# Delta and attention heads: the two lists that order the steps, written out anew for the whole segment

**Profile.** One profiled execution on the slowest core, in us unless ns is written; L12 is line 12 of the kernel. 1 busy time (PEld: TensorE's weight loads), 2 busy tenths in 40 slices (PEclk: granted clock), 3 DMA queues, 4 the chain that ended last, 5 costly groups with the idle time before them and its releaser, 6 DMA issues. The chain is left out here.

```text
span 1240.9 us, 18873 instructions; the slowest of 8 cores (1207.7 to 1240.9 us)
## 1 busy us (share of the span) xinstructions
PE 1068.2 (86%) x7503; PEld 986.5 (80%) x7503; DVE 508.4 (41%) x980; ACT 306.1 (25%) x760; POOL 310.5 (25%) x453
## 2 busy tenths in 40 slices
PE   5988999999899999989998997466788778787967
PEld 4787777989899999989998997355677667677867
DVE  4730245156767771212222222153555565542312
ACT  5610233101111111111310111334443454320101
POOL 3410111211111111111111111127456445640012
PEclk9998999999999999999999999678999999989989
DMA  7748311344534343444444343812022111135471
GB/s 199 180 115 212 89 45 38 98 100 119 125 114 115 107 105 99 121 123 127 117 112 116 118 124 97 251 58 70 8 65 64 28 54 56 28 82 156 115 276 39
DMA packets 86955, 132.28 MB, mean 107 GB/s; under 512 B 28700, under 2 KB 41540, under 8 KB 86740
## 3 DMA queue, kind: packets, MB, share of 16 engines
q1 hardware_dynamic: 78580, 117.16, 34.6%
q10 hardware_dynamic: 8288, 13.91, 3.4%
HBM read 113.34 MB, written 17.70 MB: 106 GB/s over the span
## 5 line engine op out<-in xcount | busy, mean ns | idle before, releaser
L519 PE MATMUL bank<-hH,wL 128*128 128x344 f32 (+1 forms) x960 | 314.4, 328 | 28.2 <-POOL wL L342 28.2
L520 PE MATMUL bank<-hL,wH 128*128 128x344 f32 (+1 forms) x960 | 312.5, 326 | 0.0
L521 PE MATMUL bank<-hH,wH 128*128 128x344 f32 (+1 forms) x960 | 310.4, 323 | 0.0
L342 POOL TENSOR_TENSOR wL<-region,wH 128x512 fp32r<-128x512 f32 x84 | 110.2, 1313 | 592.2 <-ACT wH L366 591.9
L519 PEld LDWEIGHTS bank<-hH,wL 128*128 128x128 f32 x960 | 183.8, 191 | 36.1 <-POOL wL L342 32.4
L520 PEld LDWEIGHTS bank<-hL,wH 128*128 128x128 f32 x960 | 183.8, 191 | 0.1
L521 PEld LDWEIGHTS bank<-hH,wH 128*128 128x128 f32 x960 | 183.6, 191 | 0.0
L542 PE MATMUL bank<-own,region 128*128 128x144 f32 (+1 forms) x1280 | 168.6, 292 | 12.0 <-DMA region<-in_w_in 11.1
L542 PEld LDWEIGHTS bank<-own,region 128*128 128x128 f32 x1280 | 164.4, 194 | 15.0 <-DMA region<-in_w_in 8.1
L653 DVE TENSOR_TENSOR region<-bank,inv_rms 128x344 f32<-128x344 f32 (+1 forms) x47 | 24.0, 518 | 318.5 <-PE bank L521 304.4
L366 ACT ACTIVATE wH<-region 128x512 fp32r<-128x512 f32 x84 | 52.7, 629 | 273.5 <-PE bank L521 191.8
(11 more groups left out here) (276 smaller groups left out, 1647.8 us busy)
## 6 DMA issues: line engine op xcount, KB each, us to landing
region<-in_w_in SPq DMA_DIRECT2D x244, 256.0 KB, 4.3
wide_scratch<-region ACTq DMA_DIRECT2D x16, 521.5 KB, 3.9
region<-in_x_T SPq DMA_DIRECT2D x16, 520.0 KB, 6.1
shared_yv<-in_w_out SPq DMA_DIRECT2D x10, 512.0 KB, 5.6
shared_yk<-in_w_out SPq DMA_DIRECT2D x10, 512.0 KB, 4.9
shared_decays<-sums_scratch SPq DMA_DIRECT2D x8, 576.0 KB, 4.3
shared_yk<-wide_scratch SPq DMA_DIRECT2D x8, 521.5 KB, 4.3
shared_yv<-wide_scratch SPq DMA_DIRECT2D x8, 521.5 KB, 4.8
```

The costliest lines, as they stand in the source:

```text
L342: pool.tensor_tensor(wL[m % 2][:, :, :], raw[slot(s * NCH + c)][:, :, :], wH[m % 2][:, :, :].bitcast(F32), ALU.subtract).then_inc(low_read ...
L519: pe.matmul(o, wL[m % 2][:, k, :], hH[:, kk, a:b], start=first, stop=False)
L520: pe.matmul(o, wH[m % 2][:, k, :], hL[:, kk, a:b], start=False, stop=False)
L521: last = pe.matmul(o, wH[m % 2][:, k, :], hH[:, kk, a:b], start=False, stop=end)
```

**Old kernel.**

| what | value |
|---|---|
| time, median of 3 runs | 1231.15 us |
| profiled execution, core 0 (slowest), span | 1240.9 us |
| its spans over the 8 cores | 1207.7 to 1240.9 us |
| PE (TensorE matmul) busy | 1068.2 us, 86% |
| PEld (weight load) busy | 986.5 us, 80% |
| DVE (VectorE) busy | 508.4 us, 41% |
| ACT (ScalarE) busy | 306.1 us, 25% |
| POOL (GpSimd) busy | 310.5 us, 25% |

**Computes.**

```python
def _dsa_block(qb, ..., slopes):                    # attention on the selected keys
    ...
    logits = jnp.einsum('bqhgd,bqshd->bqhgs', qb, k_sel).astype(jnp.float32) * (HEAD_DIM_A ** -0.5)
    logits = logits - slopes[None, None, :, :, None] * dist[:, :, None, None, :]
    logits = jnp.where(valid[:, :, None, None, :], logits, -jnp.inf)
    p = jax.nn.softmax(logits, axis=-1).astype(v_sel.dtype)
    return jnp.einsum('bqhgs,bqshd->bqhgd', p, v_sel)

def _gated_delta(q, k, v, g, beta, s0, chunk):      # delta rule, chunk by chunk
    ...
    a_mat = jnp.where(strict, jnp.einsum('bnhid,bnhjd->bnhij', kb, k) * decay, 0.0)
    m_mat = a_mat + jnp.eye(chunk, dtype=f32)
    sol = lax.linalg.triangular_solve(m_mat, rhs, left_side=True, lower=True, unit_diagonal=True)
    ...
    def step(s, inp):
        u_n, w_n, qg_n, qk_n, kd_n, gl_n = inp
        v_new = u_n - jnp.einsum('bhcd,bhde->bhce', w_n, s)
        o = jnp.einsum('bhcd,bhde->bhce', qg_n, s) + jnp.einsum('bhij,bhje->bhie', qk_n, v_new)
        s = s * jnp.exp(gl_n)[..., None, None] + jnp.einsum('bhcd,bhce->bhde', kd_n, v_new)
        return s, o

y = x + jnp.concatenate([o_a, o_b], axis=-1) @ w_out
```

**Change tried.** The program that built the two lists (a share of the segment for each part, and the steps of each part spread over its share by a weight) is taken out, and both lists are written out step by step. The set of steps is the same, and so is all that each step does.

```diff
-def weave(*lists):
-    placed = []
-    for n, (start, end, part) in enumerate(lists):
-        costs = [COST.get(step[0], 0.0) + 0.01 for step in part]
...
-ORDER = weave(
-    (0.078, 0.554, D_STEPS), (0.072, 0.892, E_STEPS), (0.634, 0.993, F_STEPS), (0.144, 0.613, N_STEPS), (0.000, 0.760, A_STEPS), (0.601, 0.981, U_STEPS), (0.080, 0.366, P_STEPS), (0.610, 0.610, [("D_mask", 2), ("D_mask", 3)]), (0.036, 0.150, steps("D_keys", 2)), (0.052, 0.802, O_STEPS))
-
-FIRST_ORDER = weave((0.0, 0.1, [("R_rows", 0)]), (0.0, 0.4, N_STEPS), (0.3, 0.6, V_STEPS), (0.4, 1.0, A_STEPS))
+ORDER = [
+    ("D_keys", 0), ("D_keys", 1), ("A_logits", 0), ("D_gram", 0), ("E_read", 0), ("D_decay", 0), ("A_bias", 0), ("O_part", 0), ("D_gram", 1),
+    ("E_state", 0), ("D_product", 0), ("P_square", 0), ("A_logits", 1), ("D_decay", 1), ("A_bias", 1), ("E_read", 1), ("U_queries", 0), ("D_gram", 2),
+    ("D_product", 1), ("O_part", 1), ("D_decay", 2), ("U_logits", 0), ("N_turn", 0), ("U_bias", 0), ("P_square", 1), ("E_state", 1), ("P_norms", 0),
+    ("U_exp", 0), ("O_part", 2), ("D_product", 2), ("N_turn", 1), ("E_read", 2), ("N_turn", 2), ("E_state", 2), ("O_part", 3), ("E_read", 3),
+    ("O_part", 4), ("N_turn", 3), ("U_turn_p", 0), ("U_values", 0), ("E_state", 3), ("D_mask", 0), ("F_first", 0), ("P_scale", 0), ("E_read", 4),
+    ("D_mask", 1), ("F_first", 1), ("U_scale", 0), ("E_state", 4), ("A_max", 0), ("N_turn", 4), ("F_w4", 0), ("E_read", 5), ("N_squares", 0),
+    ("F_w4", 1), ("U_turn_o", 0), ("A_exp", 0), ("E_state", 5), ("F_z4", 0), ("E_read", 6), ("F_z4", 1), ("A_turn_p", 0), ("F_x5", 0), ("E_state", 6),
+    ("O_part", 5), ("P_out", 0), ("F_x5", 1), ("E_read", 7), ("N_norms", 0), ("F_z5", 0), ("A_turn_p", 1), ("O_part", 6), ("E_state", 7), ("F_z5", 1),
+    ("R_rows", 0), ("N_gates", 0), ("D_inverse", 0), ("F_x6", 0), ("E_read", 8), ("O_part", 7), ("A_values", 0), ("A_scale", 0), ("F_x6", 1),
+    ("F_z6", 0), ("E_state", 8), ("F_z6", 1), ("A_turn_o", 0), ("F_solve", 0), ("D_mask", 2), ("F_solve", 1), ("D_mask", 3), ("F_solve", 2),
+]
+FIRST_ORDER = [
+    ("N_turn", 0), ("V_turn", 0), ("N_turn", 1), ("N_turn", 2), ("V_turn", 1), ("N_turn", 3), ("V_turn", 2), ("N_turn", 4), ("N_squares", 0),
+    ("V_turn", 3), ("N_norms", 0), ("A_logits", 0), ("A_bias", 0), ("A_logits", 1), ("A_bias", 1), ("A_max", 0), ("A_exp", 0), ("R_rows", 0),
+    ("N_gates", 0), ("A_turn_p", 0), ("A_turn_p", 1), ("V_turn", 4), ("A_values", 0), ("A_scale", 0), ("A_turn_o", 0),
+]
```

More of the change, by code:

```diff
@@ L876 @@
 UNIT_HEAD = 1
-def weave(*lists):
-    placed = []
-    for n, (start, end, part) in enumerate(lists):
-        costs = [COST.get(step[0], 0.0) + 0.01 for step in part]
[L885 to L889, removed]
 TURN_BANKS = (6, 0)
 TURNS = ("V_turn", "N_turn", "A_logits", "A_turn_p", "A_values", "A_turn_o", "U_logits", "U_turn_p", "U_values", "U_turn_o", "P_out")
-READ_OUT = {"A_logits": "A_bias", "A_values": "A_scale", "U_logits": "U_bias", "U_values": "U_scale"}
@@ L898, in in_turn @@
[L898 to L918, removed]
@@ L925 @@
 N_PAIRS = (TILES + 1) // 2
 TURNS_OF_V = NT * KV // 4 + 1
[L927 to L938, removed]
@@ L940 @@
-COST = {"D_gram": 3, "E_read": 1, "E_state": 1, "F_first": 3, "F_w4": 4, "F_z4": 8, "F_x5": 6, "F_z5": 8, "F_x6": 3, "F_z6": 3, "F_solve": 8,
-        "V_turn": 4, "N_turn": 4, "A_logits": 5, "A_max": 4, "A_exp": 4, "A_scale": 2, "N_norms": 3, "N_gates": 7, "P_norms": 5, "P_scale": 8, "A_turn_p": 4, "A_values": 8, "A_turn_o": 1, "U_logits": 3, "U_turn_p": 3, "U_values": 6, "U_turn_o": 1, "P_out": 2, "O_part": 9}
-ORDER = weave(
-    (0.078, 0.554, D_STEPS), (0.072, 0.892, E_STEPS), (0.634, 0.993, F_STEPS), (0.144, 0.613, N_STEPS), (0.000, 0.760, A_STEPS), (0.601, 0.981, U_STEPS), (0.080, 0.366, P_STEPS), (0.610, 0.610, [("D_mask", 2), ("D_mask", 3)]), (0.036, 0.150, steps("D_keys", 2)), (0.052, 0.802, O_STEPS))
```

**Predicted.** The prediction took TensorE's program order to bound the heads: 1231 us less 17 us from the recurrence's links, with bank waits cancelling and nothing from segments 8 and 9 or the ramp, gives 1214 us, 1197 to 1235 in 8 of 10 cases.

**Outcome.** New time over old: 0.9601, so faster.

With the new lists the kernel takes 1183.75 us (median of 4 runs, 1178.45 to 1190.02) against 1232.41 us before on the same chip (4 runs). The ratio is 0.9601, 95% interval 0.9539 to 0.9663: 49 us faster. The prediction was 1214 us with a range of 1197 to 1235. In some executions of any kernel here one die runs at a lower clock and the time is some per cent longer; the ratios leave these out.

A forecast was written before the change was run, and what follows sets the result against it.

The forecast's parts named there:

- TensorE's order bounds the heads: In the heads the kernel is bound by TensorE's program order; a full segment lasts 40 us.
- The recurrence's links lose 17 us: Six full segments: of 23.3 us waits at the state and `xn` links, three quarters go, about 17 us.
- The waits on the shared bank cancel: Six full segments: N's closer turns cost 3 us, spreading A's turns among F returns most of 5.0 us; these cancel.
- The ramp: nothing either way: In the ramp before the full segments loads dominate, so the change gives nothing either way.
- Segments 8 and 9: nothing: In segments 8 and 9 the O steps are only regrouped, with as many bare links as before: nothing.
- `D_keys` under the solves: At the segment's edge, the 3 us of `D_keys` on VectorE move under the solves.
- The danger that `F_first` waits for the inverted blocks: `D_inverse` later, `F_first` earlier: 4 us more wait in each of eight heads, nothing else won, gives 1263 us; slower 0.09.

**Why the prediction was wrong.**

The forecast was 1214 us, a gain of 17 us; measured were 1183.75 us, a ratio of 0.9601 (0.9539 to 0.9663), a gain of 49. The direction was right, the size by a factor of nearly three too small. The main cause of the gain: in the steady part of the heads TensorE's program order no longer runs into waits. Over six full segments (from head 0's first state copy to head 6's, mean of eight cores) the time fell from 234.6 to 192.7 us. TensorE's named idle time fell from 40.4 to 10.6 us, and what it lost by running at half clock from 11.1 to 1.9 us; 3 to 4 us are not resolved. Another 10 us went in the ramp before them. Which steps' places bring that about is shown in part only: with the block-inverse steps (F) alone back at the end of the segment the whole gain was gone (234.2 us), but the costs of the groups don't add up (last point).

**TensorE's order bounds the heads.** Right for the full segments. On the slowest core of each trace TensorE was busy for 194.6 of 240 us before and for 186.2 of 202 us after, in nearly the same part of the program. It was not the busiest engine in every slice of the heads: in the 28th, before the first full segment, GpSimd was at 7 tenths and TensorE at 6.

**The recurrence's links lose 17 us.** Right in size, 17.9 us over six segments (22.5 to 4.6), and that by luck, as the reason holds for the smaller part. The forecast gave the waits to links with no other step behind them on TensorE. The three of these in the old list waited for 0.44 us each, 7.9 us in six segments, and one is left, so 5.3 us went that way. The longest wait, 1.9 us a segment before the sixth read of the state and 10.1 us in all, was no bare link: VectorE had the state update standing behind five small operations (`N_gates`) and made it 3.7 us after its matmul. And fillers alone don't do it. The recurrence's steps at their new places in the old list made the kernel slower, ratio 1.0228 (1.0156 to 1.0300), and six segments 22.9 us longer: the wait before the sixth read stayed, at 2.4 us a segment, and as other steps that share a bank came to stand side by side, the waits on it grew by 10 us. In the new list those same places are worth 15.4 us: with the recurrence alone put back, six segments took 208.1 us.

**The waits on the shared bank cancel.** This step failed. The forecast had the turns of N closer together (3 us worse in six segments) and attention's turns spread (most of 5 us better), and set both to nothing. Measured, the turns of N do wait for each other, 5.1 us in six segments, but all waits on that bank together fell from 15.6 to 5.1 us. The forecast had read the two largest rows of that kind (5.0 and 3.4 us) and left the other four, 7.8 us, out; these are gone too.

**The clock.** The forecast had no term for it, and it was 9.2 us. Before, the granted clock fell to half for 3.4 us one to six times in six segments, and on every core for 6.8 or 13.7 us more in the last of them, which is nearly half of the loss. On one core TensorE was busy for 1.50 of 3.40 us at full clock, and the next 3.4 us ran at 0.51. After, none of the stretches up to 1031 us on the slowest core shows less than 1.00. Idle time that goes gives back a second time at the clock, but not always: with F alone put back, the named idle time was 7.7 us below that of before and the clock's loss 9.6 us above it, and six segments took 234.2 us.

**The ramp: nothing either way.** This step failed too. From the first turn of N to the first state copy the kernel took 100.7 us before and 90.6 after. V's turns now stand in the time in which the attention loads come in, and TensorE's wait for these loads fell from 6.5 to 0.5 us, while that for V's own load rose from 1.9 to 4.8. With the old list of the first segment alone put back the ramp took 93.8 us, so by one trace of each 3.2 us are that list's and the rest the other's.

**Segments 8 and 9: nothing.** Nearly right: from the last head's first state copy to the end there are 77.5 us before and 80.3 after; nothing here shows why it is 2.8 us more.

**`D_keys` under the solves.** The forecast named it as a help. Alone in the old list it gave a ratio of 0.9998 (0.9959 to 1.0037): nothing.

**The danger that `F_first` waits for the inverted blocks.** It did not come about: after, TensorE waits less than 0.05 us a segment before it, though the distance to `D_inverse`, by the places in the lists, fell from 1.09 to 0.63 of a segment.

**Which steps carry the gain: open.** F, begun in the middle of the segment and not at its end, is the nearest to it: with F alone put back, the time was that of before, ratio 1.0009 (0.9971 to 1.0046). But each other group put back alone cost too: over six segments 15.4 us (the recurrence), 59.4 us (turns, attention and output norm) and 106.9 us (gram, decay and inverse), against a gain of 41.9. In the last two, VectorE's `N_gates` came to wait for norms that GpSimd made late, once for 27.0 us, with a step of the recurrence behind it. The kernels before and after have no such wait in these segments, so the last two say what an unlucky mixture costs, and not what the group is worth. Two single moves made in the old list gave as little as `D_keys`: `N_gates` out of the recurrence all but removed the 1.9 us wait, the one at `F_x6` grew from 0.2 to 0.9 us a segment and the clock cost 5.5 us more, and six segments took 236.9 us; with attention's later half spread over F as well, 230.0 us, ratio 0.9994 (0.9953 to 1.0034). F moved forward alone in the old list wasn't tried, so what it is worth without the rest stays open, and so does how the 42 us divide among the groups: as they hang together, no such division need exist.

**What to carry to other kernels.**

When several engines walk one list in order, read for each step what stands in front of it on every engine, and not only what fills the gap on the busiest: the worst waits here came from five small operations of VectorE in front of a link of the recurrence. Judge such a list whole, since half of a good order can be slower than the old one (1.0228 and 1.0835 here), and a change of one step may only move the wait. When you size it, add up all waits of the bounding engine in the stretch, the small rows and the ramp too, and the time at half clock that idle stretches bring with them.

**What the runs showed of the hardware.**

Two operations of `N_gates`, `by_a` and `by_k`, on 9 elements a partition, took 7.8 and 4.6 times as long before as after (medians). Instructions of lines L1639 and L1641 before, and of the same two after (durations min/median/max ns):

```profile
L1639 DVE TENSOR_TENSOR by_a<-ssq,by_v x8: 170/1257/1261, 789.6 to 1058.5; 128x9 f32<-128x9 f32 x8
L1641 DVE SCALAR_TENSOR_TENSOR by_k<-by_a,gates x8: 168/1184/1187, 789.8 to 1059.8; 128x9 f32<-128x9 f32 x8
```

```profile
L1593 DVE TENSOR_TENSOR by_a<-ssq,by_v x8: 154/162/279, 791.2 to 1017.6; 128x9 f32<-128x9 f32 x8
L1595 DVE SCALAR_TENSOR_TENSOR by_k<-by_a,gates x8: 168/260/2483, 791.4 to 1017.8; 128x9 f32<-128x9 f32 x8
```

Before, they ran while GpSimd was at its masks of 128x512 (two, 2.49 us in all, from 935.99 us, beside 1.26 us from 936.02 and 1.19 us from 937.32 on VectorE). On the eight cores before, 107 of these 128 operations ran beside such a mask, took 1.18 to 1.27 us, and ended within 0.03 us of the end of a mask; the other 21 took 0.17 us. `by_q`, which has one input from SBUF, took 0.15 to 0.17 us beside a mask. After, most of them run beside GpSimd's small operations of 0.2 to 0.3 us and take at most 0.28 us; one of eight still took 2483 ns. In the segment shown the two waits make 2.1 us of the 2.7 that VectorE spent on `N_gates`. Both read two tensors from SBUF. The Trainium skill, "GPSIMD Engine Reference", section "Specifications", says that GpSimd shares its SBUF interfaces with VectorE, and that VectorE's instructions with two SBUF inputs contend with it. The trace agrees: each waited for about one mask (1.25 us). With `N_gates` alone moved in the old list the fourth of its operations, `by_k`, took 0.17 us (median of eight cores, 1.18 before) and the first, `by_v`, 1.20 us (0.16 before), so it is the neighbour on GpSimd and not the operation that makes it slow. No run moved the masks alone.
